# First stage of a gated recurrence layer: who sums the modulation products and who rounds the normalised input

## What was changed

All sixteen modulation sums of the first stage are made on VectorE, and Pool's products and ScalarE's adding up are gone. ScalarE finishes each sum into scale and shift (`make_mods`), and it rounds every k-tile. The weights of the first three heads are split in two pieces, the 256 columns of k-tiles 0 and 1 first, the other 768 later, and TensorE takes the units of k-tiles 0 and 1 for all three heads in turn.

```diff
-        HALVED, ROUNDED, SUMMED = 2, 3, 3
+        HALVED = 2
+        FIRST_COLS = slice(0, HALVED * P)
+        OTHER_COLS = slice(HALVED * P, D)
...
-            def shift_times(k):
-
-                m = ada_items.index((SHIFT1, k))
-                pool.wait_ge(*ada_arrived(m))
-                pool.wait_ge(cond_made, 1)
-                pool.tensor_tensor(ada_slot(m), ada_slot(m), cond[:, :], ALU.mult).then_inc(shift_product, 1)
-
             for i in range(NT):
                 root_x(i)
-            for k, u in enumerate(own_units):
-                if k >= SUMMED - 1 and k + 1 < KD:
-                    shift_times(k + 1)
+            for u in own_units:
                 copy_own(u)
...
+            def first_split_hi(h):
+
+                i = at["f", h]
+                sa.wait_ge(raw_in[i % RAW], 16)
+                sa.activation(w_split[:, h, 0, FIRST_COLS], raw[:, i % RAW, FIRST_COLS], ACT.Copy).then_inc(first_hi, 1)
+
+            def other_split_hi(h):
+
+                i = at["f", h]
+                sa.wait_ge(raw_in[i % RAW], 16)
+                sa.activation(w_split[:, h, 0, OTHER_COLS], raw[:, i % RAW, OTHER_COLS], ACT.Copy).then_inc(w_hi, 1)
+
+            def make_mods(k):
+
+                sa.wait_ge(scale_biased, 1)
+                sa.wait_ge(mods_summed, 2 * k + 1)
+                sa.activation(mods[:, SCALE1, k:k + 1], mod_acc[:, SCALE1, k:k + 1], ACT.Identity,
+                              bias=scale1_bias[:, k:k + 1], scale=vec[:, VEC["pre_mix"]][:, k:k + 1]).then_inc(scale_made, 1)
+                sa.wait_ge(mods_summed, 2 * k + 2)
+                sa.activation(mods[:, SHIFT1, k:k + 1], mod_acc[:, SHIFT1, k:k + 1], ACT.Identity,
+                              bias=vec[:, VEC["ada_b"]][:, SHIFT1 * KD + k:SHIFT1 * KD + k + 1]).then_inc(shift_made, 1)
...
-                if k < ROUNDED:
-                    sa.wait_ge(h_scaled, u + 1)
-                    sa.activation(hT[:, 0, k, cols], h_f32[:, u % SCALED, 0:width], ACT.Copy).then_inc(h_rounded, 1)
-
-            def shift_sum(k):
-
-                m = ada_items.index((SHIFT1, k))
-                sa.wait_ge(shift_product, k - SUMMED + 1)
-                sa.activation(ada_slot(m), ada_slot(m), ACT.Copy,
-                              accum_out=mod_acc[:, SHIFT1, k:k + 1]).then_inc(shift_summed, 1)
-                sa.wait_ge(shift_summed, k - SUMMED + 1)
-                sa.wait_ge(shift_made, k)
-                sa.activation(mods[:, SHIFT1, k:k + 1], mod_acc[:, SHIFT1, k:k + 1], ACT.Identity,
-                              bias=vec[:, VEC["ada_b"]][:, SHIFT1 * KD + k:SHIFT1 * KD + k + 1]).then_inc(shift_made, 1)
...
-            split_hi(("f", 0))
+            first_split_hi(0)
+            make_mods(0)
             scale_unit(0)
             move_x(NT - 1)
             scale_unit(1)
-            split_hi(("f", 1))
+            first_split_hi(1)
+            first_split_hi(2)
+            make_mods(1)
             scale_unit(2)
             scale_unit(3)
-            split_hi(("f", 2))
-            for u in range(2 * HALVED, len(UNITS)):
-                k = UNITS[u][0]
-                scale_unit(u)
-                if k + 1 < KD:
-                    shift_sum(k + 1)
+            other_split_hi(0)
+            other_split_hi(1)
+            make_mods(2)
+            scale_unit(2 * HALVED)
+            other_split_hi(2)
+            for k in range(HALVED + 1, KD):
+                make_mods(k)
+                scale_unit(HALVED + k)
...
-            def scale_tile(k):
-
-                link(ada_sum(ada_items.index((SCALE1, k))))
-                ve.tensor_scalar(mods[:, SCALE1, k:k + 1], mod_acc[:, SCALE1, k:k + 1], scale1_bias[:, k:k + 1],
-                                 vec[:, VEC["pre_mix"]][:, k:k + 1], ALU.add, ALU.mult).then_inc(scale_made, 1)
-
-            def shift_tile(k):
-                link(ada_sum(ada_items.index((SHIFT1, k))))
-                col = SHIFT1 * KD + k
-                ve.tensor_scalar(mods[:, SHIFT1, k:k + 1], mod_acc[:, SHIFT1, k:k + 1], ada_b[:, col:col + 1], None,
-                                 ALU.add).then_inc(shift_made, 1)
+            def sum_mods(v, k):
+                ada_sum(ada_items.index((v, k))).then_inc(mods_summed, 1)
...
+            def first_split_lo(h):
+
+                ve.wait_ge(first_hi, h + 1)
+                ve.tensor_tensor(w_split[:, h, 1, FIRST_COLS], raw[:, at["f", h] % RAW, FIRST_COLS],
+                                 w_split[:, h, 0, FIRST_COLS].bitcast(F32), ALU.subtract).then_inc(first_lo, 1)
+
+            def other_split_lo(h):
+
+                ve.wait_ge(w_hi, h + 1)
+                ve.tensor_tensor(w_split[:, h, 1, OTHER_COLS], raw[:, at["f", h] % RAW, OTHER_COLS],
+                                 w_split[:, h, 0, OTHER_COLS].bitcast(F32), ALU.subtract).then_inc(w_lo, 1)
...
-                if k < ROUNDED:
-                    ve.wait_ge(h_rounded, u + 1)
-                else:
-                    ve.wait_ge(h_scaled, u + 1)
-                    if k >= KD - NT // 2:
-
-                        ve.wait_ge(x_squared, NT)
-                    link(ve.tensor_copy(hT[:, 0, k, cols], h_f32[:, u % SCALED, :]))
+                ve.wait_ge(h_rounded, u + 1)
...
+                    ve.tensor_tensor(scale1_bias[:, :], scale1_bias[:, :], vec[:, VEC["pre_mix"]], ALU.mult).then_inc(scale_biased, 1)
...
-            scale_tile(0)
+            sum_mods(SCALE1, 0)
             normalise_x(NT - 1)
-            shift_tile(0)
-            split_lo(("f", 0))
+            sum_mods(SHIFT1, 0)
+            first_split_lo(0)
             split_unit(0)
-            scale_tile(1)
+            sum_mods(SCALE1, 1)
             split_unit(1)
-            shift_tile(1)
-            split_lo(("f", 1))
+            sum_mods(SHIFT1, 1)
+            first_split_lo(1)
+            first_split_lo(2)
+            sum_mods(SCALE1, 2)
             split_unit(2)
+            sum_mods(SHIFT1, 2)
             split_unit(3)
-            scale_tile(2)
-            split_lo(("f", 2))
-            shift_tile(2)
+            other_split_lo(0)
+            other_split_lo(1)
+            sum_mods(SCALE1, 3)
+            split_unit(2 * HALVED)
+            other_split_lo(2)
+            sum_mods(SHIFT1, 3)
             start_bound()
-            scale_tile(3)
-            for k in range(2, KD):
+            for k in range(HALVED + 1, KD):
+                if k + 1 < KD:
+                    sum_mods(SCALE1, k + 1)
+                    sum_mods(SHIFT1, k + 1)
                 split_unit(HALVED + k)
-                if k + 2 < KD:
-                    scale_tile(k + 2)
...
+                    pe.wait_ge(first_lo, h + 1)
+                if k == HALVED:
...
-            start_tile(0, 0)
-            start_tile(1, 0)
-            start_tile(0, 1)
-            start_tile(1, 1)
+            for h in range(START_HEADS):
+                start_tile(0, h)
+                start_tile(1, h)
             keep_busy(2 * F_BANKS[START_HEADS], BEHIND)
-            for u, h in [(2, 0), (3, 0), (2, 1), (3, 1), (0, 2), (1, 2), (2, 2), (3, 2)]:
-                start_tile(u, h)
+            for u in (2, 3):
+                for h in range(START_HEADS):
+                    start_tile(u, h)
             for u in range(2 * HALVED, len(UNITS) - 1):
...
```

More of the change, by code:

```diff
@@ L229, in hybrid_layer @@
         ada_used = sem("ada_used")
-        shift_product = sem("shift_product")
-        shift_summed = sem("shift_summed")
+        mods_summed = sem("mods_summed")
         shift_made = sem("shift_made")
         scale_made = sem("scale_made")
+        scale_biased = sem("scale_biased")
+        first_hi = sem("first_hi")
+        first_lo = sem("first_lo")
         w_hi = sem("w_hi")
@@ L369, in ada_summed @@
         def ada_summed(m):
[L371 to L375, removed]
+            if m < STARTS:
+                return mods_summed, m + 1
             return ada_used, m - STARTS + 1
@@ L570, in scale_unit @@
                               bias=mods[:, SHIFT1, k:k + 1], scale=mods[:, SCALE1, k:k + 1]).then_inc(h_scaled, 1)
-                if k < ROUNDED:
-                    sa.wait_ge(h_scaled, u + 1)
-                    sa.activation(hT[:, 0, k, cols], h_f32[:, u % SCALED, 0:width], ACT.Copy).then_inc(h_rounded, 1)
-            def shift_sum(k):
-                m = ada_items.index((SHIFT1, k))
-                sa.wait_ge(shift_product, k - SUMMED + 1)
-                sa.activation(ada_slot(m), ada_slot(m), ACT.Copy,
-                              accum_out=mod_acc[:, SHIFT1, k:k + 1]).then_inc(shift_summed, 1)
-                sa.wait_ge(shift_summed, k - SUMMED + 1)
-                sa.wait_ge(shift_made, k)
-                sa.activation(mods[:, SHIFT1, k:k + 1], mod_acc[:, SHIFT1, k:k + 1], ACT.Identity,
-                              bias=vec[:, VEC["ada_b"]][:, SHIFT1 * KD + k:SHIFT1 * KD + k + 1]).then_inc(shift_made, 1)
+                sa.wait_ge(h_scaled, u + 1)
+                if k >= KD - NT // 2:
```

(2 more changed lines are left out.)

## The computation

```python
mod = (cond @ ada_w[i] + ada_b[i])[:, None, :]            # cond = silu(c), one row of 1024
sh1, sc1, g1, sh2, sc2, g2 = jnp.split(mod, N_MOD, axis=-1)
h = rmsnorm(x, pre_mix_g[i]) * (1.0 + sc1) + sh1          # x: 1024 tokens x 1024 channels
proj = h @ w_in                                           # four blocks of 1024 columns
q, fz, i, g = jnp.split(proj, [...], axis=-1)
f = lb + (1.0 - lb) * jax.nn.sigmoid(fz)                  # forget gates
...
x = x + g1 * rmsnorm(y, post_mix_g[i])                    # y: gated recurrence of q, f, i, g, times w_out
h = rmsnorm(x, pre_ffn_g[i]) * (1.0 + sc2) + sh2
y = conv_ffn(h, ffn_w_up[i], ffn_dw_w[i], ffn_dw_b[i], ffn_w_down[i])
x = x + g2 * rmsnorm(y, post_ffn_g[i])
```

## Where the time went without the edit

| | |
|---|---|
| time, median of 3 runs | 450.2 us (448.84 to 450.56) |
| profiled execution, its own time | 447.83 us |
| its span on the slowest core | 446.1 us |
| TensorE busy | 423.2 us, 95% of the span |
| VectorE busy | 281.2 us, 63% |
| ScalarE busy | 156.5 us, 35% |
| Pool busy | 65.3 us, 15% |
| mean granted TensorE clock | 0.919 on that core, 0.919 to 0.937 over the cores |

### One profiled run, no edit

How to read it: one execution, slowest core, us unless ns; L and a number is a source line. 1 busy time by engine, 2 the same in 40 slices (tenths; PEclk the granted TensorE clock), 3 DMA queues, 4 the chain that set the end, 5 groups by cost and what they waited for, 6 DMA issues and landing times.

```text
span 446.1 us, 7781 instructions; the slowest of 8 cores (440.7 to 446.1 us)
## 1 busy us (share of the span) xinstructions
PE 423.2 (95%) x3158; PEld 389.8 (87%) x3158; DVE 281.2 (63%) x543; ACT 156.5 (35%) x265; POOL 65.3 (15%) x111
## 2 busy tenths in 40 slices
PE   5879689999999999999999999999899999999994
PEld 2857568899989998899999999999699999999993
DVE  1988996897239524664475533253578776777675
ACT  5664863243222222013211113120365344444443
POOL 2603888401001100000000000000000000000000
PEclk9988899999999999998888888888888899999998
DMA  7996851455706745279242110799954999999601
GB/s 204 321 335 216 271 177 47 134 188 164 211 12 186 222 159 163 74 221 313 90 136 97 47 48 1 225 308 338 340 206 152 289 334 330 316 309 327 209 1 48
DMA packets 23942, 86.65 MB, mean 194 GB/s; under 512 B 2657, under 2 KB 2785, under 8 KB 23906
## 3 DMA queue, kind: packets, MB, share of 16 engines
q1 hardware_dynamic: 19298, 69.37, 48.2%
q0 software_dynamic: 4608, 16.78, 11.9%
HBM read 85.62 MB, written 0.52 MB: 193 GB/s over the span
## 4 chain that ended last, share of the span: by engine, by line
PE 43%; issue 42%; DVE 7%; ACT 1%; DVEq 0%; POOLq 0%; POOL 0%; ACTq 0%
PE ps L1323 18%; PE ps L1287 15%; PE ps L1364 3%; DVE hT L887 3%; PE ps L1339 2%; DVE ada_first L845 2%; PE ps L1264 1%; ACT h_f L569 1%; PE ps L1393 1%; ACT hT L573 1%; DVE hT L886 0%; PE ps L1344 0%; PE ps L1381 0%; DVE ada_raw L845 0%; DVE w_split L868 0%
## 5 line engine op out<-in xcount | busy, mean ns | idle before, releaser
L1323 PE MATMUL ps<-w_split,hT 128*128 128x256 f32 x768 | 104.9, 297 | 0.0
L1287 PE MATMUL ps<-hT,w_split 128*128 128x512 f32 x384 | 93.3, 402 | 9.1 <-DVE hT L887 8.2
L1323 PEld LDWEIGHTS ps<-w_split,hT 128*128 128x128 f32 x768 | 99.5, 206 | 0.6
L1287 PEld LDWEIGHTS ps<-hT,w_split 128*128 128x128 f32 x384 | 73.5, 194 | 26.8 <-DVE hT L887 10.1
L1552 PEld LDWEIGHTS ps<-h,ffn_w 128*128 128x128 f32 x672 | 81.9, 199 | 1.5
L1552 PE MATMUL ps<-h,ffn_w 128*128 128x130 f32 x672 | 82.1, 283 | 0.0
L845 DVE SCALAR_TENSOR_TENSOR ada_raw<-ada_raw,cond 128x1024 f32<-128x1024 f32 x32 | 38.5, 1223 | 8.4 <-DMA ada_raw<-ada 8.1
L529 POOL DMA_DIRECT2D ada_raw<-ada x32 | 17.6, 550 | 158.3 <-DVE ada_raw L845 158.3
L646 ACT ACTIVATE v_ring<-ps,vec 128x256 f32<-128x256 f32 x24 | 11.4, 473 | 74.1 <-PE ps L1323 74.1
L1562 PE MATMUL ps<-wd_split,act_split 128*128 128x512 f32 x132 | 35.6, 410 | 0.0
L781 ACT ACTIVATE conv<-ps,vec 128x128 f32<-128x128 f32 x42 | 19.2, 457 | 42.0 <-PE ps L1552 41.9
(11 more groups left out here) (181 smaller groups left out, 514.0 us busy)
## 6 DMA issues: line engine op xcount, KB each, us to landing
ffn_w<-w_up SPq DMA_DIRECT2D x44, 512.0 KB, 7.2
ada_raw<-ada POOLq DMA_DIRECT2D x32, 512.0 KB, 5.9
ffn_w<-w_down SPq DMA_DIRECT2D x22, 512.0 KB, 8.4
ada_first<-ada SPq DMA_DIRECT2D x16, 512.0 KB, 10.8
x_sb<-x SPq DMA_DIRECT2D x8, 512.0 KB, 10.0
raw<-w_f SPq DMA_DIRECT2D x8, 512.0 KB, 11.1
raw<-w_i SPq DMA_DIRECT2D x8, 512.0 KB, 6.5
raw<-w_q SPq DMA_DIRECT2D x8, 512.0 KB, 4.7
```

What stands on the lines that cost most here:

```text
L1287: last = pe.matmul(ps[:, 2 * F_BANKS[h] + half, :], w_split[:, s, a, k * P:(k + 1) * P], hT[:, b, k, half * BANK:(half + 1) * BANK], start ...
L1323: last = pe.matmul(ps[:, bank, 0:2 * P], hT[:, a, k, tile * P:(tile + 1) * P], w_split[:, s, b, at_k:at_k + 2 * P], start=(k == 0 and m == ...
```

## Measured

The kernel now needs 1.6% less time.

The changed kernel took 443.34 us (median of 4 runs, 442.21 to 445.51) against 450.19 us before (4 runs, 448.84 to 450.56), 6.85 us less by the medians. The ratio is 0.9842, 95% interval 0.9822 to 0.9862, which is 7.1 us less, 6.2 to 8.0.

What follows compares the result with a forecast made beforehand. VectorE was taken to bound the first stage, held up by Pool's products, with TensorE the bound after the change. 8.4 us earlier less about 0.7 us gave 450.2 - 7.7 = 442.5 us, range 439.0 to 446.0.

Steps and rivals of the forecast that it cites:

- Pool holds up the path from beside it: First stage, about 45 to 64 us: Pool's product, off the chain of waits, stretches VectorE's subtraction to 3.30 us from 1.22.
- The pace and the new bound: First stage, per k-tile: VectorE falls from about 5.4 to 3.64 us, so TensorE at 4.15 us becomes the bound.
- ScalarE beside VectorE: First stage: ScalarE's scaling, rounding and two short finishes take about 2.9 us per k-tile and keep up.
- All behind the start moves with it: After the three heads: the rest is TensorE's work and moves earlier with the start, by 8.4 us before small deductions.
- small things: Deduction of about 0.7 us for small waits and a lower granted clock while the first units come in gaps.
- The slower case: 160 to 300 us: denser start lowers granted clock from 0.86 to 0.79, kernel 454.9 us; slower by over 0.5%: chance 0.03.

## Review

### Why the prediction was right, and where its sum was off

**The main cause.** The kernel became faster (443.34 us against 450.19 us, ratio 0.9842) mainly because Pool no longer runs five 128x1024 products beside VectorE. Before, VectorE's subtraction, which TensorE waits for in the first stage, took 3.30 us beside such a product and 1.22 us without; now all take 1.22 to 1.24 us. The parts of the change were also run one by one, in a set of runs where the kernel before took 429.86 us; their ratios are to it. Five products put back into the changed kernel, read by nothing, left only 0.9945: about 1.0% of the time came back, two thirds of the gain. Removing the products and giving VectorE their sums, with nothing else changed, gave 0.9891 (interval 0.9844 to 0.9939), although VectorE then had more to do. Moving the rounding of k-tiles 3 to 7 to ScalarE, alone, gave 0.9958. Both together, with the weights split whole and the first units in TensorE's old order, gave 0.9835; 1.09% and 0.42% make 1.51% of these 1.65%, within the intervals.

**Pool holds up the path from beside it: right.** The prediction read this from two durations of one instruction. The times show the form of it: the subtraction of 55.40 us ended at 58.70, and the product, begun at 54.69 before it, had ended at 57.63. The 1.07 us left are close to its own length of 1.22 us. So it waited for the product's end rather than ran slowly. This is what the Trainium skill says in "SBUF — State Buffer", sections "Who interferes with whom" and "SBUF: two separate sides": a VectorE instruction with two SBUF inputs contends with a GpSimd instruction that reads SBUF, and whichever starts first holds the shared ports for its whole length. The trace agrees, with 1.07 us here and 1.09 us in the changed kernel with five products put back.

**The pace and the new bound: right, with two terms off that cancel.** Per k-tile 3.64 us of VectorE and 4.15 us of TensorE were forecast, so TensorE becomes the bound, with k-tile 2 ready near 41 us, k-tile 3 near 47.4 us, and the three heads done at 68.2 us. Measured on the slowest core: k-tile 2 ready at 40.56 us (39.34 + 1.22), TensorE on k-tile 3 from 46.73 us, 0.7 us sooner, and then 114 matmuls in 27.39 us without a wait. That is 0.240 us each and 4.33 us per k-tile, where 0.23 us and 4.15 us were put in: the granted clock of this core was down to 0.81 from 54 to 58 us, and the price came from a stretch at 1.00. At the mean rate the three heads end at 74.12 - 24 x 0.24 = 68.4 us.

```profile
54.00:58.00 4.00, 4.00 (x17) 3.34 (x16) 3.03 (x6) 3.64 (x9) 0.53 (x3) 0.81 0.80 304
```

**Why k-tile 2 is ready so early: not worked out in the prediction.** It was ready at 47.91 us before (45.06 + 2.85) and at 40.56 us after, so most of the start's gain is there already. Two VectorE instructions ahead of it had stood beside products and took 3.43 and 2.85 us in place of 1.22 us, 3.84 us of these 7.35. In the median of the cores k-tile 2 was ready at 46.48 us before, at 43.41 us with only the sums moved, and at 40.95 us with the whole change but the weight pieces and TensorE's order. ScalarE rounds k-tile 2 in each of them, so the second step comes from the new order of VectorE's sums, from ScalarE's finishing them, or from both; which, and how much of it reaches the end of the kernel, is not shown.

**ScalarE beside VectorE: close, not exact.** It was said to keep up with 2.9 us per k-tile. For k-tile 6 it took 2.97 us (54.31 to 57.28), but the two k-tiles before it took 4.5 us each, with a table load of 1.28 us in each, which the prediction left out. VectorE waited 3.9 us for its roundings in all. It cost TensorE nothing: k-tile 6, the first behind both loads, was ready at 58.64 us, and TensorE came to it near 46.73 + 3 x 4.33 = 59.7 us.

**All behind the start moves with it: the step that was off.** The sum gave 8.4 us less 0.7 us for small things, 7.7 us; 6.85 us came by the medians. The interval of the measured ratio is 6.2 to 8.0 us, so this shortfall is not clear of noise. The profiles show what the step left out. The start itself delivered: the first key turn, the first work of TensorE behind it, came 8.0 us earlier on the slowest cores (81.98 to 73.97 us) and 7.4 us in the median of the cores. The rest, from that turn to the end, did not stay the same, and it went two ways:

| | rest before | rest after | mean granted clock (median of the die) | clock from 160 to 300 us |
|---|---|---|---|---|
| cores 0 to 3 | 364.0 to 364.2 us | 362.6 to 362.8 us | 0.922 to 0.939 | 0.86 to 0.95 |
| cores 4 to 7 | 361.1 to 364.8 us | 364.5 to 366.5 us | 0.935 to 0.930 | 1.00 to 0.94 |

The time is that of the slowest core, which was core 1 before and core 7 after; on these two the rest is 364.1 us (446.1 - 82.0) and 366.5 us (440.5 - 74.0). The prediction read the clock from core 1 alone. The rest became shorter on the die whose clock rose and longer on the die whose clock fell; core 6 or 7 is the slowest in all four runs of the changed kernel. How much of the 2.4 us the clock makes, and whether the change or chance placed it so, is not settled: the kernel before has one profile. Where the granted clock was near 1.00, the change without its weight pieces and TensorE's order brought 429.86 - 422.75 = 7.1 us.

**The other side.** The slower case was a denser start that brings the clock from 160 to 300 us down to 0.79, for 12.4 us more. It was 0.94 to 0.95 there on all cores. On cores 4 to 7 this is a fall, from 1.00, so a milder form of that case is not ruled out.

### What to carry to other kernels

Before giving elementwise work to an idle Pool, look at the longest and the shortest duration of each VectorE instruction with two SBUF inputs: if one form has two lengths, see what Pool ran when it was long. Work handed to Pool cost VectorE 1.6 us once and 2.1 to 2.2 us four times here, more than the 1.22 us that VectorE needs to do the same sum itself. Another order on VectorE may only pick another victim: with the rounding moved to ScalarE and the products kept, the sum took 3.43 us and the subtraction 1.23 us. And price a gain in the first stage by the slowest core at the end, not only by the stage, with the granted clock read on both dies: here one die kept its gain and the other lost part of it.

### What the runs showed of the hardware that was not expected

Pool's copies suffer in turn. Two copies of one column take 0.30 us alone and 2.31 us beside VectorE's long instructions (kernel before, Pool's timeline). They ended at 54.49 us, with VectorE's sum, which ended at 54.45, and the product behind them came later:

```profile
52.18 2.31 POOL L482 COPY h_own<-h_f 128x1 f32<-128x1 f32 x2
...
56.34 0.30 POOL L483 COPY h_own<-h_f 128x1 f32<-128x1 f32 x2 [3.46 <-ACT h_f L583]
```

The first line is of the kernel before, the second of the changed one. So Pool was busy without a break from 49.41 to 65.5 us before, 5.3 to 5.4 us per k-tile, although product and copies take 2.34, 0.30 and 0.29 us where nothing holds them up.

A one-input rounding on VectorE was not delayed beside the product. At 54.68 us it took 0.68 us, and the product begun 0.01 us later took 2.94 us, where one begun at 44.49 us took 2.34 us: here the product took 0.6 us longer, which fits a wait for the rounding's end. In neither case did the instruction that came first lose time.

```profile
54.68 0.68 DVE L886 CAST hT<-h_f 128x1024 fp32r<-128x1024 f32 x1
...
44.49 2.34 POOL L490 TENSOR_TENSOR ada_first<-ada_first,cond 128x1024 f32<-128x1024 f32 x1
```

One kernel, the one before, took 450.2 us in one set of runs and 429.9 us in the other, at granted clocks of about 0.93 and 0.99 of the 2.4 GHz level. In the stretches of lower clock in the first set it was 0.81 (cores of one die from 200 to 360 us, those of the other from 320 us on, kernel before). The Trainium skill has in "TensorE: Matmul & The Clock Gate", section "Seeing it yourself", a current limit that takes a whole die to 13/16 of the 2.4 GHz clock; 0.81 in these rows agrees. In the second set 80 to 300 us of all cores show 1.00, in the changed kernel with five products put back and in the one with the weights split whole, so all cores at work on matmuls do not bring that level every time.

```profile
200.00:240.00 40.00, 40.00 (x584) 38.64 (x583) 21.09 (x42) 8.34 (x16) 2.11 (x4) 0.81 0.53 168
...
360.00:400.00 40.00, 40.00 (x261) 38.16 (x261) 25.29 (x63) 15.14 (x28) 0.00 (x0) 0.81 0.85 271
```

The first row is of core 1, the second of core 7.
